# Expert weights read in runs of 2,048 and 1,536 columns in a two-layer hybrid decoder trunk

## What was changed

Every job, narrow or wide, now has the same 46 units: gate of columns 0 to 2,047, eight units, one for each 128 rows; up of the same; gate and up of columns 2,048 to 3,583 (eight units of 768 KB each); then all 14 down units. In a wide job gate takes banks 0 to 3 and up banks 4 to 7 in the first run; the second has three banks each. The SwiGLU products get a tile of 2,048 columns, turned in five parts; down starts only after both runs. The two parts of the earlier job's result are scattered after units 3 and 4 into banks 4 to 7 and added before the first up unit. The ring's order of slots is laid out over a pair of jobs (92 units), in which some slots come back after 13 units instead of 14.

```diff
+RUNS = (UNIT, D_FF - UNIT)
+JOB = ([(kind, m, k) for m in range(len(RUNS)) for kind in ("gate", "up") for k in range(KT)]
+       + [("down", c, h) for c in range(FF_CHUNKS) for h in range(2)])
...
+Y_AT, WIDE_SCATTER_AFTER, WIDE_ADD_AT = 4, (3, 4), (7, 8)
+WIDE_SILU_AT, WIDE_PRODUCT_AT = (12, 27), (19, 35)
+WIDE_TURN_AFTER, WIDE_PARTS_AT = (18, 19, 34, 35, 35), (23, 24, 39, 40, 40)
...
+GATE_BANK, UP_BANKS = 0, ((4, 5, 6, 7), (3, 6, 7))
...
+ROUNDS = -(-2 * JOB_UNITS // len(SLOT_ORDER))
+PAIR_SLOTS = [s for r in range(ROUNDS) for n, s in enumerate(JOB_ORDER) if r == 0 or n != 2 * r]
...
+def units_between(s):
+
+    use = ALL_SLOTS + PAIR_SLOTS
+    return min(n - max(k for k in range(n) if use[k] == use[n]) for n in (s, s + 2 * JOB_UNITS) if n < len(use))
...
-                parts = unit_parts(unit)
-                if narrow and kind != "down":
-                    cols = 2 * NARROW_COLUMNS[m]
-                    parts = UNIT // cols
-                    return parts, rows_of(gate if kind == "gate" else up, h * parts * P, parts, 2 * NARROW_AT[m], cols)
                 if kind == "down":
                     r0 = (4 * m + 2 * h) * P
-                    return parts, down[r0:r0 + 2 * P, :].rearrange("(p k) n -> p k n", k=2)
-                return parts, rows_of(gate if kind == "gate" else up, h * parts * P, parts, m * 2 * BANK, UNIT // parts)
+                    return 2, down[r0:r0 + 2 * P, :].rearrange("(p k) n -> p k n", k=2)
+                return 1, rows_of(gate if kind == "gate" else up, h * P, 1, m * UNIT, RUNS[m])
...
                 for i in range(JOB_UNITS):
-                    place, landed, _ = raw_place(MOE_AT + i, job)
-                    sp.wait_ge(unit_used, n0 + (i - len(SLOT_ORDER) + 1))
-                    parts, src = job_source(units[i], *weights, narrow=units is NARROW_JOB)
-                    sp.dma_start(place.rearrange("p (k n) -> p k n", k=parts), src).then_inc(landed, 16)
+                    place, landed, _ = raw_place(s0 + i)
+                    sp.wait_ge(unit_used, n0 + (i - units_between(s0 + i) + 1))
+                    parts, src = job_source(JOB[i], *weights)
+                    sp.dma_start(place[:, 0:job_columns(JOB[i])].rearrange("p (k n) -> p k n", k=parts), src).then_inc(landed, 16)
...
+                for i, (kind, m, h) in enumerate(JOB):
+                    if i in (0, SECOND_HALF):
+                        pe.wait_ge(h_ready, JOBS_TURNED + 2 * job + (2 if i else 1))
+                    if (kind, m, h) == ("gate", 1, 0):
+                        pe.wait_ge(silu_done, silus + 1)
+                    if (kind, m, h) == ("up", 0, 0):
                         pe.wait_ge(x_added, TT * job)
+                    if (kind, m, h) == ("up", 1, 0):
+                        pe.wait_ge(actt_ready, turned + 2)
+                        pe.wait_ge(slots_t_ready, job + 1)
+                    if kind == "down" and h == 0 and m >= 4:
+                        pe.wait_ge(actt_ready, turned + (m - 1))
                     multiply(i).then_inc(unit_used, 1)
-                    if i in SCATTER_AFTER:
-                        scatter(job, SCATTER_AFTER.index(i))
+                    if i in WIDE_SCATTER_AFTER:
+                        t = WIDE_SCATTER_AFTER.index(i)
+                        pe.wait_ge(y_ready, job)
+                        if t:
+                            pe.wait_ge(h_ready, JOBS_TURNED + 2 * job + 2)
+                        for half in range(2):
+                            last = scatter_half(t, half, 4 + 2 * t + half)
+                        last.then_inc(scattered, 1)
```

More of the change, by code:

```diff
@@ L95 @@
 TRANSPOSE_AFTER = {c: LAST_UP[c + 1] for c in range(FF_CHUNKS - 1)} | {FF_CHUNKS - 1: FFN.index(("down", FF_CHUNKS - 3, 1))}
[L98 to L111, removed]
@@ L114 @@
[L114 to L123, removed]
@@ L126 @@
[L126 to L135, removed]
@@ L136, with job_columns, last_of @@
-GATHER_BANKS = (7, 3)
+RUNS = (UNIT, D_FF - UNIT)
+JOB = ([(kind, m, k) for m in range(len(RUNS)) for kind in ("gate", "up") for k in range(KT)]
+       + [("down", c, h) for c in range(FF_CHUNKS) for h in range(2)])
+def job_columns(unit):
+    return UNIT if unit[0] == "down" else RUNS[unit[1]]
+SECOND_HALF = JOB.index(("gate", 0, KT // 2))
+NARROW_COLUMNS, NARROW_AT = tuple(n // 2 for n in RUNS), (0, RUNS[0] // 2)
+JOB_UNITS = len(JOB)
+def last_of(kind, m):
+    return max(i for i, u in enumerate(JOB) if u[:2] == (kind, m))
@@ new lines @@
+Y_AT, WIDE_SCATTER_AFTER, WIDE_ADD_AT = 4, (3, 4), (7, 8)
+WIDE_SILU_AT, WIDE_PRODUCT_AT = (12, 27), (19, 35)
+WIDE_TURN_AFTER, WIDE_PARTS_AT = (18, 19, 34, 35, 35), (23, 24, 39, 40, 40)
+WIDE_SLOTS_AFTER, WIDE_SLOTS_AT, NARROW_GATHER_AFTER = 20, 25, 40
+NARROW_SILU_AT, NARROW_PRODUCT_AT = (8, 24), (16, 32)
+NARROW_TURN_AFTER, NARROW_COPY_AT = (17, 33), (18, 34)
+X_SUMS_AFTER = {34 + b: b for b in range(4)}
+NARROW_Y_AT, SCATTER_AFTER, NARROW_ADD_AT = 0, (5, 10), (6, 11)
+NARROW_SLOTS_AFTER, NARROW_SLOTS_AT, WIDE_GATHER_AFTER = 21, 22, 36
@@ L144 @@
 NORM_TURNED, OUT_TURNED, JOBS_TURNED = (0, 9, 13, 22), (4, 17), 22
-assert JOB_UNITS % SPLIT_SLOTS == 0 and DENSE_AT % LAYER_SPLIT == 0
+assert DENSE_AT % LAYER_SPLIT == 0
 MASK_SLOTS = [RAW_SLOTS + k for k in range(3)]
@@ L247, in hybrid_trunk @@
         ffn = ctx.enter_context(ExitStack())
-        gate_s = sb("gate_s", TT * BANK, stack=ffn)
-        act_s = sb("act_s", TT * BANK, stack=ffn)
+        products = sb("products", 2 * TT * BANK, stack=ffn)
+        gate_s, act_s = (products[:, k * TT * BANK:(k + 1) * TT * BANK] for k in range(2))
         narrow_act, act_even = landing("narrow_act", 2 * TT * BANK, stack=ffn)
@@ L325, in high_slot, with raw_place @@
         def high_slot(s):
[L327 to L338, removed]
+            return s % LAYER_SPLIT if s < MOE_AT else (s - MOE_AT) % JOB_UNITS % SPLIT_SLOTS
+        def raw_place(s, pair=None):
+            p = ALL_SLOTS[s]
             if p < LATE_SLOT:
@@ L344, in raw_place, with low_place @@
                 place = {LATE_SLOT: late[:, :], H_SLOT: h_slot[:, :], SPARE_SLOT: spare[:, :], ACT_SLOT: narrow_act[:, :], Y_SLOT: y_slot[:, :]}[p]
[L345 to L351, removed]
+            count = 16 * ALL_SLOTS[:s + 1].count(p)
+            if pair is not None:
+                count = pair * (16 * PAIR_SLOTS.count(p)) + count
             return place, unit_landed[p], count
-        def low_place(s, job=None):
-            p = slot_of(s, job)
+        def low_place(s):
+            p = ALL_SLOTS[s]
             if p < LATE_SLOT:
@@ L359, in low_place, with weight_parts @@
             return {LATE_SLOT: late_lo[:, :], H_SLOT: h_slot_lo[:, :], SPARE_SLOT: spare_lo[:, :]}[p]
-        def weight_parts(s, k, lo=0, n=BANK, width=BANK, job=None):
+        def weight_parts(s, k, lo=0, n=BANK, width=BANK):
             a = k * width + lo
             hi = high_slot(s) * UNIT + a
-            return w_hi[:, hi:hi + n], low_place(s, job)[:, a:a + n]
+            return w_hi[:, hi:hi + n], low_place(s)[:, a:a + n]
         def turned_block(b, parts):
@@ L378, in turned_activations, with wide_activations, wide_turned, wide_products @@
             return [act_parts[c % 2][:, h * n:(h + 1) * n] for h in range(2)]
[L380 to L400, removed]
+        def wide_activations(q):
+            if q in (2, 3):
+                return [(job_hi, job_lo)[q - 2][:, h * BANK:(h + 1) * BANK] for h in range(2)]
+            a, b = (0, BANK) if q == 4 else (q * 2 * BANK, (q + 1) * 2 * BANK)
+            return [act_even[:, a:b], y_parts[:, a:b]]
+        def wide_turned(q):
+            return ps_all[:, (3 + 2 * q) * BANK:(5 + 2 * q) * BANK] if q < 2 else ps[:, q - 2, :]
+        def wide_products(q):
+            return products[:, 2 * q * BANK:(2 * q + 2) * BANK] if q < 2 else products[:, (q - 2) * BANK:(q - 1) * BANK]
+        def wide_block(b):
+            q, at = (b // 8, b % 8) if b < 16 else (b // 4 - 2, b % 4)
+            return [t[:, at * P:(at + 1) * P] for t in wide_activations(q)]
         def h_bank(h, b):
@@ L434, in wide_done @@
         def wide_done(passes):
-            return FF_CHUNKS + (WIDTH_UNITS + 1) * (passes - 1)
+            return [FF_CHUNKS + n * (passes - 1) for n in (2, 3, 5)]
         def pair_heads(k):
@@ L496, in load_dense, with job_source @@
                         load(n0 + i, n0 + i, UNIT, 4, rows_of(gate if kind == "gate" else up, h * 4 * P, 4, c * BANK, BANK))
-            def job_source(unit, gate, up, down, narrow=False):
+            def job_source(unit, gate, up, down):
                 kind, m, h = unit
-                parts = unit_parts(unit)
-                if narrow and kind != "down":
-                    cols = 2 * NARROW_COLUMNS[m]
-                    parts = UNIT // cols
-                    return parts, rows_of(gate if kind == "gate" else up, h * parts * P, parts, 2 * NARROW_AT[m], cols)
                 if kind == "down":
                     r0 = (4 * m + 2 * h) * P
```

(193 more changed lines are left out.)

54 lines of the change are left out of this document (28 added, 26 removed).

## The computation

```python
D_MODEL, SEQ, D_FF, N_EXPERTS, TOP_K_EXPERTS = 1024, 256, 3584, 8, 2

def swiglu(h, w_gate, w_up, w_down):
    return (jax.nn.silu(h @ w_gate) * (h @ w_up)) @ w_down

def moe_swiglu(h, router, we_gate, we_up, we_down):
    logits = (h @ router).astype(F32)
    top_val, top_idx = lax.top_k(logits, TOP_K_EXPERTS)
    gates = jax.nn.softmax(top_val, axis=-1)
    dense_gate = jnp.sum(jax.nn.one_hot(top_idx, N_EXPERTS, dtype=F32) * gates[..., None], axis=-2)
    out = jnp.zeros_like(h)
    for e in range(N_EXPERTS):
        out = out + dense_gate[..., e:e + 1].astype(h.dtype) * swiglu(h, we_gate[e], we_up[e], we_down[e])
    return out

def reference(x, ...):
    ...
    for layer in range(DEPTH):
        x = mixer_block(x, *mix_params[layer])
        h = rmsnorm(x, ffn_norms[layer])
        x = x + (swiglu(h, *ffn_params[0]) if layer % 2 == 0 else moe_swiglu(h, *ffn_params[1]))
    return rmsnorm(x, final_norm)
```

## The kernel as it stood

| | |
|---|---|
| time, median of 3 | 1336.7 us (1335.21 to 1337.3) |
| profiled execution: own time, span | 1334.69 us, 1332.9 us |
| busy: TensorE, VectorE, ScalarE | 96%, 48%, 39% |
| HBM read | 437.82 MB, 329 GB/s over the span |
| chain that ended last | TensorE 84%, DMA 9%, VectorE 2%, ScalarE 2% |

### One profiled run, no edit

The page is one execution under the profiler, slowest core; times in us unless marked ns, Lnnn a source line. Parts: engine busy times, 40 slices in busy tenths (PEclk is TensorE's granted clock), DMA queues, the critical chain, the costliest instruction groups (busy, mean ns, idle before and its releaser), DMA issues.

```text
span 1332.9 us, 15881 instructions
## 1 busy us (share of the span) xinstructions
PE 1279.5 (96%) x6283; PEld 891.7 (67%) x6283; DVE 644.6 (48%) x580; ACT 518.0 (39%) x440; POOL 12.5 (1%) x21
## 2 busy tenths in 40 slices
PE   5999999999999999999979999999999999999997
PEld 4988788888878884443448884438886345888342
DVE  4666544444555653001159880119983116996101
ACT  4464443444344631000058750018762006875001
POOL 0000000000000000000000000000000000000000
PEclk9999999999999997999989999999999999999999
DMA  6744576665555489999999999999999999999995
GB/s 232 259 149 145 203 256 233 231 211 189 170 162 185 154 317 384 419 403 407 415 411 413 406 422 412 407 416 411 406 418 412 401 420 409 413 408 421 414 409 246
DMA packets 113076, 439.89 MB, mean 330 GB/s; under 512 B 7152, under 2 KB 21488, under 8 KB 88176
## 3 DMA queue, kind: packets, MB, share of 16 engines
q1 hardware_dynamic: 112000, 435.75, 84.1%
q10 hardware_dynamic: 1008, 3.15, 0.6%
HBM read 437.82 MB, written 1.05 MB: 329 GB/s over the span
## 4 chain that ended last, share of the span: by engine, by line
PE 84%; DMA 9%; DVE 2%; ACT 2%; SPq 1%; issue 1%; POOL 0%; DVEq 0%; POOLq 0%; ACTq 0%
PE ps_all L1298 19%; PE ps_all L1300 19%; PE ps_all L1299 19%; PE ps_all L1679 18%; DMA raw<-in_l_we_gate 6%; PE ps_all L1667 2%; DMA h_slot<-in_l_we_down 2%; PE ps_all L1717 2%; SPq L542 1%; DVE raw_lo L845 1%; ACT lent_lo L585 1%; PE ps_all L1595 1%; PE ps_all L1653 1%; PE ps_all L1744 1%; PE ps_all L1745 0%
## 5 line engine op out<-in xcount | busy, mean ns | idle before, releaser
L845 DVE TENSOR_TENSOR raw_lo<-raw,lent_lo 128x2048 fp32r<-128x2048 f32 (+2 forms) x150 | 336.1, 2247 | 213.2 <-ACT lent_lo L585 212.8
L585 ACT ACTIVATE lent_lo<-raw 128x2048 fp32r<-128x2048 f32 (+2 forms) x150 | 280.6, 1880 | 206.7 <-PE ps_all L1300 105.4
L1298 PE MATMUL ps_all<-raw_lo,h_all 128*128 128x512 f32 (+2 forms) x512 | 198.4, 387 | 10.7 <-DVE raw_lo L845 5.5
L1300 PE MATMUL ps_all<-lent_lo,h_all 128*128 128x512 f32 (+2 forms) x512 | 195.4, 382 | 0.0
L1299 PE MATMUL ps_all<-lent_lo,h_all 128*128 128x512 f32 (+2 forms) x512 | 195.3, 381 | 0.0
L1679 PE MATMUL ps_all<-raw,narrow_rows 128*64 128x512 f32 (+1 forms) x688 | 139.6, 551 | 4.4 <-issue 4.4
L1300 PE MATMUL ps_all<-lent_lo,narrow_rows_lo 128*128 128x512 f32 x336 | 132.5, 394 | 0.0
L1299 PE MATMUL ps_all<-lent_lo,turned_one_lo 128*128 128x512 f32 x336 | 132.1, 393 | 0.0
L1298 PEld LDWEIGHTS ps_all<-raw_lo,h_all 128*128 128x128 f32 x512 | 96.5, 188 | 29.8 <-issue 6.6
L1300 PEld LDWEIGHTS ps_all<-lent_lo,h_all 128*128 128x128 f32 x512 | 96.6, 189 | 15.9
L1299 PEld LDWEIGHTS ps_all<-lent_lo,h_all 128*128 128x128 f32 x512 | 96.6, 189 | 15.0
(11 more groups left out here) (278 smaller groups left out, 1518.9 us busy)
## 6 DMA issues: line engine op xcount, KB each, us to landing
raw<-in_l_we_gate SPq DMA_DIRECT2D x70, 1024.0 KB, 18.3
raw<-in_l_we_up SPq DMA_DIRECT2D x60, 1024.0 KB, 15.4
raw<-in_l_we_down SPq DMA_DIRECT2D x54, 1024.0 KB, 18.2
masks<-in_l_we_down SPq DMA_DIRECT2D x30, 1024.0 KB, 19.1
masks<-in_l_we_gate SPq DMA_DIRECT2D x24, 1024.0 KB, 15.5
raw<-in_l_w_in SPq DMA_DIRECT2D x24, 912.0 KB, 4.8
masks<-in_l_we_up SPq DMA_DIRECT2D x15, 1024.0 KB, 18.3
h_slot<-in_l_we_up SPq DMA_DIRECT2D x15, 1024.0 KB, 14.4
```

Source lines behind the costliest of these rows:

```text
L585: nc.scalar.activation(slot(w_hi, high_slot(s), cols), place[:, 0:cols], ACT.Copy).then_inc(hi_ready, 1)
L845: v.tensor_tensor(low_place(s, job)[:, 0:cols], raw_place(s, job)[0][:, 0:cols], slot(w_hi, high_slot(s), cols), ALU.subtract).then_inc(lo ...
L1298: mm(dst, a_hi, b_lo, start=start, stop=False)
L1300: return mm(dst, a_hi, b_hi, start=False, stop=stop)
```

## A guess before measuring

The prediction took the transfers of the 16 DMA engines to set the pace. It summed 1336.7 - 14 (longer runs) + 3.5 (6 KB runs) + 4 (ring) + 1 (first job) = 1331, rounded down to 1329 us, range 1320 to 1338.

## Timing with the edit

Slower: a run takes 0.97% more time than it did.

The changed kernel took 1349.4 us (1347.08 to 1351.97, 4 runs) against 1336.05 us for the kernel before on the same chip: the ratio is 1.0097, 95% interval 1.0084 to 1.0109. It is 13.4 us slower, where 8 us of gain were forecast.

A forecast was written before the change was run, and what follows sets the result against it.

The forecast's parts named there:

- The sign: Whole kernel: faster by over 0.2% with chance 0.72, within 0.14, slower 0.14.
- Longer runs are worth 14 us: Expert jobs' weight transfers: 8 KB runs replace 4 KB and 2 KB ones, saving 6.5 us in narrow and 7.5 in wide jobs.
- 6 KB runs at 415 GB/s give 3.5 us back: Units of the last 1,536 columns: unpriced 6 KB runs taken halfway between two rates, 0.4 us per job, 3.5 in eight.
- The ring loses 1 to 2 us for each wide job, 4 us in all: Ends of wide jobs: faster transfers, new waits and a ring 13 slots deep at some places cost 4 us in all.
- The first job's head loses 1 us: Before the first job: its prefetch holds 1.5 MB less, costing 1 us.
- Slower if the new waits stretch each wide job by 6 us: Wide jobs: new waits stretching each by 6 us or more pass through the ring to the transfers, 1340 us; slower had chance 0.14.

## Review

### Why the prediction was wrong

The sign was wrong. The main cause is TensorE's code fetch at the loop's backward branch. In the changed kernel TensorE stood still for 6.6 and 7.0 us there, and in the kernel before for 2.1 and 2.3 us. With the loop written out, so that no engine branches back, the changed kernel took 1332.0 us instead of 1349.4 (ratios to the kernel before 0.9965 and 1.0097, so 1.3%, or 17.6 us). With 8 instructions put ahead of everything else on TensorE, which only shift where the loop's code lies, the stalls were 1.6 us or less and the time was 1335.1 us (ratio 0.9987, so 1.1%, or 14.7 us less).

- *Longer runs are worth 14 us.* Right, and if anything low. The rate over a narrow and a wide job rose from 412 to 419 or 420 GB/s, which for 352 MB is 14 to 16 us. With the loop written out in both kernels the change is 4.5 us faster (1331.99 against 1336.49).
- *6 KB runs at 415 GB/s give 3.5 us back.* Wrong. Where 768 KB units landed the window showed 422 GB/s, so nothing was given back.
- *The ring loses 1 to 2 us for each wide job, 4 us in all.* This is the step that failed, by what it left out. It was right that the end of a wide job is the ring's floor: before, an issue took 10.2 us to land there and the share dipped to 0.99. It was also right in size for the ring itself: counted as transfers missing against 420 GB/s in windows of 12 us, the three ends of wide jobs lost 4.7 us with the loop written out. But the sum priced only faster transfers and new waits, and put TensorE's stall at the branch at nothing, though the trace before already showed it, 4.4 us in all with 2.3 at most. In the changed kernel the three ends lost 23.5 us: 11.7 and 11.4 behind the two branches and 0.4 behind the wide job that leaves the loop. The 18.8 us between 23.5 and 4.7 are the branch, which agrees with the 17.6 us measured. With the code only moved by 8 instructions the three ends lost 9.5 us (3.2, 3.4 and 2.9), and the 14.0 us between 23.5 and 9.5 agree with the 14.7 measured.
- *How a stall of 5 us more becomes 7 us and more.* After standing still for 6.6 us TensorE ran at a granted clock of 0.50 from 820.9 to 825.0 us, the lower of its two levels (1.2 instead of 2.4 GHz), and its first 24 matmul records took 7.80 us. With the code moved they took 5.42 us at 1.00. So the first branch costs 5.0 us of stall and 2.4 us of clock; at the second, by the same records, it is 5.7 us and about 2. TensorE frees the slots that late, and the ring, already near its floor, has nothing left to hand to the transfers, which set the pace.
- *The first job's head loses 1 us.* Too small. The first 22 slots hold 20.5 MB instead of 22, and from 506 to 518 us the rate was 193 instead of 365 GB/s, 4.9 us. Holding back 2 MB of that prefetch in the kernel before, with its loop written out, cost about 3 us in the end.
- *Slower if the new waits stretch each wide job by 6 us.* Right in how a loss reaches the end (a ring at its floor passes a late TensorE straight on), wrong in where it comes from: the written-out kernel has all those new waits and is faster. How much of the 4.7 us is the ring of 13 slots, the 768 KB units or the new waits wasn't taken apart.

### What to carry to other kernels

Where transfers set the pace through a ring, look at how much queued work is left at its lowest point, and then at every idle time of the consumer near that point, however short. Here 4.4 us of it behind a loop's branch cost about 1 us in the kernel before, and 13.6 us of it about 17 us in the changed one, whose ring stood lower (both by writing the loop out). TensorE's idle time on "issue" just behind that branch was code fetch, and 8 instructions ahead of the loop changed it from 13.6 to 2.9 us. So compare variants with the loop written out, or with a few filler instructions ahead of it, before judging the idea. When run lengths grow but units shrink in bytes while slots are counted in units, recount how many bytes the prefetch holds.

### What the runs showed of the hardware

- The same code cost 1349.4 or 1335.1 us depending on 8 instructions at its start.
- A backward branch of TensorE stood at 1.3 to 2.3 us in the kernels that resumed on one fetched block and at 6.6 to 7.0 us in the one that needed two; there the two fetches began 5.6 and 6.0 us apart.
- SyncE was hit as well. Behind its branch it issued nothing from 774.0 to 780.27 us, and the queue with the other engines' code had three packets from 764 to 784 us, against a single one from 750 to 772 us before. The kernel moved by 8 instructions has this gap too (770.3 to 776.7 us) and was faster than the changed one by 14.7 us. Against the kernel with the loop written out it was 2.9 us slower (ratios 0.9987 and 0.9965), and that holds the gap and the 2.9 us for which TensorE still stood, not taken apart. So the gap was a small part of the loss.
- Runs of 6 KB moved at 422 GB/s, as fast as those of 8 KB, with 4 KB at 409 and a mix with 2 KB at 393.
